# Latent attention's input projection: one four-byte product against three products of rounded halves

## What was changed

Each `mla_in` chunk takes two ring places: ScalarE rounds it into the second (`mla_high`), VectorE leaves the remainder in the first (`mla_low`). Tokens are written rounded into `whi_xa`, with their remainders in `x2lo`; for these, the exact tokens are formed once more (ScalarE `xf6` for the context, VectorE `x2f` for the tokens). TensorE runs three products in place of one. The first two roundings of weights after chunk 0 stand in `norm(5)`, and the six modulation chunks and their products are dealt out anew.

```diff
+                def input_halves(i):
+                    no = take_both("mla_in", i)
+                    eng.wait_ge(vector_done, step("mlow", i))
+                    return tiles(low[:, (no + 1) % RING, :], 256), tiles(low[:, no % RING, :], 256)
...
+                def unit(n, both):
+                    (hi, lo), at = both, slice(P * (n % 2), P * (n % 2) + P)
                     for k in range(KT):
-                        mm(o, w[:, k, P * (n % 2):P * (n % 2) + P], xa[:, k, cs], k == 0, k == KT - 1)
+                        mm(bank(n % 6), hi[:, k, at], whi_xa[:, k, :], k == 0, False)
+                        mm(bank(n % 6), lo[:, k, at], whi_xa[:, k, :], False, False)
+                        mm(bank(n % 6), hi[:, k, at], x2lo[:, k, :], False, k == KT - 1)
...
-        LATE_AT = (0, 1, 2, 3, 4, 5, 6)
+        LATE_AT = {2: (0,), 3: (1, 2), 4: (3, 4), 5: (5,)}
...
                 for i in range(3):
-                    w = tiles(take("mla_in", i), 256)
-                    early.append((w, held[0]))
-                    ada(i)
+                    both = input_halves(i)
+                    early.append((both, held[0]))
                     if i == 2:
+                        ada(i)
                         eng.wait_ge(scalar_done, step("ve", 5))
                     for n in (2 * i, 2 * i + 1):
-                        unit(n, w, CS)
-                    if i == 0:
+                        with_high(n, both, CS)
+                    if i == 1:
                         for t in range(KT):
                             eng.wait_ge(*step_of("sqx", t // 4))
                             mm(bank(6, 256, 512), ones, sq_x[:, t], t == 0, t == KT - 1)
...
+                for n in range(6):
+                    with_low(n, early[n // 2][0], CS)
                 for i in range(3):
-                    w, held[0] = early[i]
-                    mine = held[0]
-                    for n in (2 * i, 2 * i + 1):
-                        unit(n, w, XS)
-                        held[0] = mine
+                    both, held[0] = early[i]
+                    pair = (2 * i, 2 * i + 1)
+                    for n in pair:
+                        with_high(n, both, XS)
+                    for n in pair:
+                        with_low(n, both, XS)
                         ended(n)
...
 # ScalarE
+            def mla_high(i):
+                n = found["chunk_no", "mla_in", i][1]
+                eng.wait_ge(landed[n % RING], loads(n))
+                eng.wait_ge(*step_of("chunk", n + 1 - RING))
+                act(low[:, (n + 1) % RING, :], ring[:, n % RING, :], ACT.Copy, "mround", i).then_inc(scalar_done, 1)
             def norm(m):
...
                     eng.wait_ge(tensor_done, step("ms2c"))
                     log_mean(rs_c[:, :], bank(7, 256, 512), D, EPS)
                     root(rs_c[:, :], "rsc")
+                    mla_high(1)
+                    mla_high(2)
...
             def mla():
+                for t in range(KT):
+                    act(x3[:, t, CS], x3[:, t, CS], ACT.Identity, "xf6", t, scale=x[:, t, 1:2], bias=md[:, t, 1:2]).then_inc(scalar_done, 1)
...
                 for n in range(6, 14):
                     gate_out(n)
+                    if n in (7, 9):
+                        mla_high(5 + (n - 7) // 2)
...
 # VectorE
+            def mla_low(i):
+                n = found["chunk_no", "mla_in", i][1]
+                eng.wait_ge(scalar_done, step("mround", i))
+                tt(low[:, n % RING, :], ring[:, n % RING, :], low[:, (n + 1) % RING, :].bitcast(F32), SUB, "mlow", i).then_inc(vector_done, 1)
             def norm(m):
...
+                else:
+                    mla_low(1)
+                    mla_low(2)
...
                 eng.wait_ge(tensor_done, step("accb", m, 0))
...
             def mla():
...
-                for c in range(4, 6):
+                mla_low(5)
+                for c in range(2, 5):
                     mod_part(*LATE_MODS[c])
+                mla_low(6)
+                mod_part(*LATE_MODS[5])
```

More of the change, by code:

```diff
@@ L128, in build @@
         xlo = nc.alloc_sbuf_tensor_at("xlo", [P, KT, T], F32R, offset=wk_at + 4 * (NEW + KT * T))
+        x2lo = nc.alloc_sbuf_tensor_at("x2lo", [P, KT, 2 * T], F32R, offset=wk_at + 4 * NEW)
         hhi = nc.alloc_sbuf_tensor_at("hhi", [P, 4, T], F32R, offset=wk_at + 4 * (SCR + 8960))
@@ L264, in build @@
         sq_c, sq_x = tiles(W(0, 2048), 256), tiles(W(2048, 2048), 256)
-        cq_sq = W(18944, 2560)
+        cq_sq = W(4096, 2560)
+        x2f = tiles(W(2048, 2048), 256)
         k_rot, q_rot = table("neg_t"), table("neg_q")
@@ L836, in mla, with with_high, with_low @@
                 state = {}
-                def unit(n, w, cs, first=True, named=True):
-                    for k in range(KT):
[L841 to L845, removed]
-                        mm(o, w[:, k, P * (n % 2):P * (n % 2) + P], xa[:, k, cs], k == 0, k == KT - 1)
+                def input_halves(i):
+                    no = take_both("mla_in", i)
+                    eng.wait_ge(vector_done, step("mlow", i))
+                    return tiles(low[:, (no + 1) % RING, :], 256), tiles(low[:, no % RING, :], 256)
+                def with_high(n, both, cs):
+                    (hi, lo), at = both, slice(P * (n % 2), P * (n % 2) + P)
+                    o = bank(n % 6, cs.start, cs.stop)
+                    for k in range(KT):
+                        if n == 0:
+                            eng.wait_ge(scalar_done, step("xc6" if cs == CS else "xx6", k))
+                        mm(o, hi[:, k, at], whi_xa[:, k, cs], k == 0, False, free=True)
+                        mm(o, lo[:, k, at], whi_xa[:, k, cs], False, False, free=True)
+                def with_low(n, both, cs):
+                    hi, at = both[0], slice(P * (n % 2), P * (n % 2) + P)
+                    for k in range(KT):
+                        if n == 0:
+                            eng.wait_ge(vector_done, step("xlc6" if cs == CS else "xlx6", k // 4))
+                        mm(bank(n % 6, cs.start, cs.stop), hi[:, k, at], x2lo[:, k, cs], False, k == KT - 1, free=True)
+                def unit(n, both):
+                    (hi, lo), at = both, slice(P * (n % 2), P * (n % 2) + P)
+                    for k in range(KT):
+                        mm(bank(n % 6), hi[:, k, at], whi_xa[:, k, :], k == 0, False)
+                        mm(bank(n % 6), lo[:, k, at], whi_xa[:, k, :], False, False)
+                        mm(bank(n % 6), hi[:, k, at], x2lo[:, k, :], False, k == KT - 1)
                 def ended(n):
@@ L857, in ada @@
                 def ada(i):
-                    if i == 0:
+                    if i == 2:
                         leave("cond2", 2)
-                    for c in range(LATE_AT[i], LATE_AT[i + 1]):
+                    for c in LATE_AT[i]:
                         leave("ada", *LATE_MODS[c])
@@ L1010, in mla @@
                             eng.wait_ge(*step_of("in2_read", m, n - 6))
-                        unit(n, w, slice(0, 512))
+                        unit(n, both)
                         held[0] = mine
@@ L1482, in context @@
                     eng.wait_ge(vector_done, step("xnc", half))
-                    act(xa[:, t, CS], tiles(xn2, 512)[:, t, CS], ACT.Identity, "xc6", t, scale=x[:, t, 1:2], bias=md[:, t, 1:2]).then_inc(scalar_done, 1)
+                    act(whi_xa[:, t, CS], tiles(xn2, 512)[:, t, CS], ACT.Identity, "xc6", t, scale=x[:, t, 1:2], bias=md[:, t, 1:2]).then_inc(scalar_done, 1)
+            def mla_high(i):
[3 more added lines that the diff above has]
+                act(low[:, (n + 1) % RING, :], ring[:, n % RING, :], ACT.Copy, "mround", i).then_inc(scalar_done, 1)
             def norm(m):
@@ L1546, in ffn @@
                         act(tiles(ff_cen, 256), res[:, :, CS], ACT.Square, "sqc").then_inc(scalar_done, 1)
+                    if m == 5 and kind == "w13" and j == 20:
+                        mla_high(0)
                 norm(m)
@@ L1712, in mla @@
                     eng.wait_ge(vector_done, step("xn6", t))
-                    act(xa[:, t, XS], x3[:, t, XS], ACT.Identity, "xx6", t, scale=x[:, t, 0:1], bias=md[:, t, 0:1]).then_inc(scalar_done, 1)
+                    act(whi_xa[:, t, XS], x3[:, t, XS], ACT.Identity, "xx6", t, scale=x[:, t, 0:1], bias=md[:, t, 0:1]).then_inc(scalar_done, 1)
                 conditions(2)
@@ L1759, in mla @@
                     found["in2_read", m, n] = found["cqsq", n]
-                eng.wait_ge(vector_done, step("kr"))
-                act(k_h[64:96, :, :], over(k_rot[64:96, :], 8), ACT.Copy, "k_rope").then_inc(scalar_done, 1)
+                    if n == 2:
+                        mla_high(3)
                 for i in range(2):
@@ L1764, in mla @@
                     log_mean(rs2[:, 512 * i:512 * i + 512], bank(6), (384, 256)[i], EPS, "cqe", i)
+                    if i == 0:
+                        mla_high(4)
+                        eng.wait_ge(vector_done, step("kr"))
```

(24 more changed lines are left out.)

## The program it belongs to

```python
def mla_mixer(hc, hx, row, col, w_in, q_norm_g, w_uq, kv_norm_g, w_ukv, w_out):
    def project(h, rotate):
        cq, ckv, kr, gate = split_last(h @ w_in, (MLA_Q_RANK, MLA_KV_RANK, MLA_ROPE, MLA_WIDTH))   # 384, 256, 32, 1024
        q = (rms_norm(cq, q_norm_g) @ w_uq).reshape(b, n, MLA_HEADS, MLA_NOPE + MLA_ROPE)
        kv = (rms_norm(ckv, kv_norm_g) @ w_ukv).reshape(b, n, MLA_HEADS, MLA_NOPE + MLA_V)
        ...
    qc, kc, vc, gc = project(hc, False)
    qx, kx, vx, gx = project(hx, True)
    ...
```

## Baseline

| what | value |
|---|---|
| median of 3 runs | 1795.12 us (1794.66 to 1795.53) |
| the profiled execution: its time, its span | 1795.45 us, 1793.6 us |
| busy TensorE, VectorE, ScalarE | 1707.1 us (95%), 1286.5 us (72%), 749.5 us (42%) |
| granted TensorE clock, mean | 0.99 |
| waits of ScalarE on TensorE, all lines together the largest (one line: L1406 on L343) | 401.7 us |
| VectorE's modulation product, L2000, `ring<-ring,cond,cols`, mean of 144 | 1278 ns |
| a 1 MB load of the stream, issue to landing, median of 302 | 6.1 us |

### Its profile

How to read it: one execution, slowest core, us unless ns; L and a number is a source line. 1 busy time by engine, 2 the same in 40 slices (tenths; PEclk the granted TensorE clock), 3 DMA queues, 4 the chain that set the end, 5 groups by cost and what they waited for, 6 DMA issues and landing times. The chain is left out here.

```text
span 1793.6 us, 30064 instructions
## 1 busy us (share of the span) xinstructions
PE 1707.1 (95%) x12816; PEld 1493.1 (83%) x12816; DVE 1286.5 (72%) x1938; ACT 749.5 (42%) x974; POOL 6.3 (0%) x14
## 2 busy tenths in 40 slices
PE   2999989999999999998899999999999999999998
PEld 2999979877999989998898789999754556747898
DVE  7876887855877778997877567987552778556744
ACT  2433375333633373434652355342432445324354
POOL 0000000000000000000000000000000000000000
PEclk9999999999999999999999999999999999999999
DMA  9877535342577738883455336776152010251102
GB/s 390 346 278 281 210 118 224 144 187 116 204 292 272 314 119 336 320 314 111 154 212 192 138 141 252 274 285 225 63 204 84 1 47 1 110 230 48 48 25 94
DMA packets 48805, 331.87 MB, mean 185 GB/s; under 512 B 5257, under 2 KB 8481, under 8 KB 9377
## 3 DMA queue, kind: packets, MB, share of 16 engines
q1 hardware_dynamic: 47808, 326.79, 47.9%
q0 software_dynamic: 864, 3.17, 0.7%
HBM read 328.87 MB, written 1.07 MB: 184 GB/s over the span
## 5 line engine op out<-in xcount | busy, mean ns | idle before, releaser
L343 PE MATMUL ps<-xhi,low 128*128 128x256 f32 x2048 | 501.5, 285 | 4.2 <-ACT xhi L1406 4.2
L343 PEld LDWEIGHTS ps<-xhi,low 128*128 128x128 f32 x2048 | 362.5, 192 | 6.0 <-ACT xhi L1406 5.4
L343 PE MATMUL ps<-xhi,whi_wk 128*128 128x256 f32 x1072 | 297.8, 287 | 39.7 <-ACT xhi L1406 38.9
L343 PE MATMUL ps<-xlo,whi_wk 128*128 128x256 f32 x1072 | 290.6, 280 | 0.0
L1406 ACT ACTIVATE wk<-ps 128x256 f32<-128x256 f32 (+5 forms) x219 | 108.3, 502 | 428.8 <-PE ps L343 363.3
L343 PE MATMUL ps<-xa,ring 128*128 128x256 f32 (+1 forms) x1056 | 281.1, 424 | 5.2 <-DVE xa L1988 3.1
L1406 ACT ACTIVATE whi_wk<-ring 128x2048 fp32r<-128x2048 f32 x100 | 191.6, 1919 | 192.8 <-DMA ring<-in_stream_dram 146.0
L343 PEld LDWEIGHTS ps<-xa,ring 128*128 128x128 f32 x1056 | 197.7, 190 | 82.5 <-issue 51.4
L343 PEld LDWEIGHTS ps<-xhi,whi_wk 128*128 128x128 f32 x1072 | 202.7, 194 | 42.7 <-issue 41.0
L1985 DVE TENSOR_TENSOR low<-ring,whi_wk 128x2048 fp32r<-128x2048 f32 (+1 forms) x101 | 228.4, 2264 | 6.6 <-ACT whi_wk L1406 6.6
L343 PE MATMUL ps<-wk 64*64 64x64 f32 (+10 forms) x2712 | 210.3, 262 | 5.8 <-ACT wk L1406 4.3
(11 more groups left out here) (131 smaller groups left out, 2552.7 us busy)
## 6 DMA issues: line engine op xcount, KB each, us to landing
ring<-in_stream_dram SPq DMA_DIRECT2D x302, 1024.0 KB, 6.1
ring<-in_cond_dram SPq DMA_DIRECT2D x4, 1024.0 KB, 4.7
wk<-spread_dram POOLq DMA_DIRECT2D x4, 384.0 KB, 5.5
wk<-spread_dram POOLq DMA_DIRECT2D x2, 768.0 KB, 7.4
tab<-in_tab_dram SPq DMA_DIRECT2D x1, 1440.0 KB, 20.5
res<-in_xt_dram SPq DMA_DIRECT2D x1, 1024.0 KB, 17.5
res<-in_ct_dram SPq DMA_DIRECT2D x1, 1024.0 KB, 9.9
out_dram<-wk SPq DMA_DIRECT2D x4, 256.0 KB, 2.5
```

The source lines that it names most:

```text
L343: last[0] = nc.tensor.matmul(o, l, r, start=start, stop=stop, skip_group_check=free)
```

## Forecast, written ahead of the run

The prediction took TensorE to bound the stretch, VectorE and ScalarE having room: 21.2 us saved, minus 5.5 (norm), 0.7 (start) and 6.5 (ring), leaves 8.5 us less, 1787 us, range 1779 to 1793.5.

## Timing with the edit

New time over old: 1.0019, so close to no change.

The changed kernel takes 1799.73 us (median of 12 runs, 1797.90 to 1800.45), the kernel before, timed beside it, 1796.17 us (12 runs, 1794.54 to 1797.63): ratio 1.0019, 95% interval 1.0011 to 1.0027. It is slower by 3.6 us where 8.5 us less were forecast. The profiled execution took 1798.11 us, its span is 1796.2 us.

What follows compares the result with a forecast made beforehand.

Steps and rivals of the forecast that it cites:

- The gain of the products: Input projection: rounded products in place of 96 narrow and 64 wide four-byte matmuls remove 21.2 us of TensorE.
- The four-byte prices: Input projection: one four-byte matmul costs 0.432 us at 256 columns, 0.859 us at 512.
- The rounded ones: Input projection: three rounded products cost 0.349 us at 256 columns, 0.652 us at 512.
- The norm's delay: Norm before the projection: two subtractions ahead of its eight sums end them some 5.5 us later, and TensorE idles.
- The start: Start of the projection: TensorE outruns ScalarE's context tokens, about 0.7 us.
- The stall for the keys' weights: Weight ring: the third modulation chunk's place frees late; about 17 us against chunk 4's 10.4, a stall of 6.5 us.
- The way named as the strongest to a slower kernel: Projection: every later chunk's halves late too, four stalls of 6.5 us beside the norm's 5.5, about 1806 us; slower 0.07.

Runs made afterwards that it cites:

- two edits: Changed kernel with two roundings ahead of the norm's wait and the third modulation product ahead of chunk 5's subtraction: 1784.16 us, ratio to before 0.9928.
- all three edits: Those two reorderings in the changed kernel, plus each context tile sent through units 0 to 3 before the next: 1780.33 us, ratio to before 0.9910.

## Afterwards

### Why the prediction was wrong

The main cause of the measured 3.6 us: three products of rounded halves save 17.6 us of TensorE here, where 21.2 were forecast, and the new schedule gives back 19.4 in three places: about 14.4 as waits, and about 5 because the granted clock falls in each of them, which the prediction put at nothing. That the saving is there was shown by repairing the schedule alone, with all products kept: with two roundings moved ahead of a wait, one modulation product moved ahead of a subtraction, and the context tiles sent through four units at a time, the kernel took 1780.3 us beside 1796.8 of the kernel before, 16.4 us less.

- **The gain of the products, put at 21.2 us, is 17.6.** The four-byte prices (0.432 and 0.859 us) held. The rounded ones were mis-sized: three wide ones cost 0.695 us, not 0.652, three narrow ones 0.358 (0.120 + 0.120 + 0.118), not 0.349. The error was dividing a window by its count of instructions: 23 wide products overlap 5 us, but the starts are 0.232 us apart, in the changed kernel as in the output projection of the kernel before, where it could have been read. With 0.859 - 0.695 = 0.164 us over 64 wide matmuls and 0.432 - 0.358 = 0.074 over 96 narrow ones the gain is 10.5 + 7.1 = 17.6 us.
- **The norm's delay, put at 5.5 us, was right as a wait and too small as a cost.** VectorE subtracts two weight chunks ahead of the norm's sums, and TensorE idles 5.80 us instead of 0.39. What was left out: the clock then falls (0.59 and 0.73 of full speed in the next windows), and TensorE's own sums take 3.78 us instead of 1.99. Together 7.2 us. Moving the two roundings ahead of ScalarE's wait took 7.3 us off; the same delay, put into the kernel before on scratch, showed the same gap and the same slow sums, and the kernel took 6.0 us longer (95% interval 4.9 to 9.3), with the four-byte products untouched.
- **The start, put at 0.7 us, cost 2.8.** The first 64 products take 11.75 us where 64 x 0.120 = 7.7 would do, 4.1 us lost; the first 16 four-byte matmuls had taken 8.15 us where 6.9 would do, 1.2 us lost. ScalarE delivers a token tile about every 0.5 us; a four-byte product filled 0.43 of it, two rounded ones fill 0.24. TensorE is then half empty behind an already thin norm, and the clock falls: to 0.79 and 0.86 in two windows of 5 us, which makes 1.7 of the 2.8 us. This is a separate cost: with the norm's delay removed the clock still fell, to 0.55. With each tile sent through four units, eight products per tile, the same products took 7.74 us at full clock in the traced execution, and the kernel 1780.3 us where it had taken 1784.2 with the other two edits alone (each against the kernel before beside it: 16.4 and 12.2 us less).
- **The stall for the keys' weights, put at 6.5 us, cost 9.4.** The mechanism was right: moving the modulation product that holds their ring place ahead of a subtraction took 9.5 us off and left 0.9 us of the wait. Two sizes were off. A modulation chunk here is four products of 1.28 us, one for each of two conditions and two halves, not two: 5.1 us. So load, rounding, subtraction, products and load are 4.8 + 1.9 + 2.3 + 5.1 + 4.9 = 19.0 us, not 17, counted from the issue of chunk 5's load at 1325.86, and chunk 4's two units cover 11.1 of them (16 x 0.695), not 10.4: 7.9 us, against a gap of 7.86 in the trace. And behind the gap the clock is low again: the first three triples take 1.42, 1.28 and 0.94 us where 0.695 is the pace, 1.5 us more.
- **The sum.** 17.6 - 7.2 - 2.8 - 9.4 = -1.8 us, so 1.8 us slower. Between the two traces the same stretch, from the root in the norm (1248.84 before, 1248.10 after) to the first products behind the projection's last unit (1376.76 and 1378.09), is 2.1 us longer; the other 0.3 us of it, and what the medians (3.6 us apart) show beyond the stretch, are not assigned. Against the forecast of 8.5 us less, the parts are the products' gain (3.6 us), the norm (1.7, all of it the clock), the start (2.1), and the stall with the slow products behind it (2.9).

The way named as the strongest to a slower kernel, all four later chunks arriving late, did not happen: chunks 3, 4 and 6 were ready in time, and only one gap stands in the projection.

What the clock reacts to was told apart only in so far as the order of the first products decides, in one traced execution of each order; the kernel with all three edits still waits 1.15 us before unit 10, and nothing was tried against that.

### What to carry to other kernels

When matmuls get cheaper, the work that feeds them becomes a larger share of the same stretch: price not only the wait but also the matmuls behind it, which may run at half clock. Send each late tile through several output units (four here), so that the engine is full from the first tile on. In a ring, follow every load to the reader that frees its place: the one late reader, not the work added, set the only stall of the projection.

### What the runs showed of the hardware

TensorE's granted clock fell without a long idle gap: with the two edits its longest waits between the norm's sums and the first products were 1.45 and 1.22 us, and the window from 1265 to 1270 stands at 0.50, which is 1.2 of 2.4 GHz; the next window stands at 0.83 and the one from 1275 at 1.00. The kernel before had the same waits (1.45 and 1.22 us) and stayed at 1.00. The busy time in the profile does not tell the two apart ahead of the fall: 3.17 and 3.78 of 5 us with the two edits from 1255 to 1265, 3.55 and 3.18 before; so what sets it off stays open beyond the order of the products. The Trainium skill, "TensorE: Matmul & The Clock Gate", section "What's actually happening", has the clock at one of two levels, set by "how busy the PE has been recently"; the traces agree as far as the two levels go, with windows at 0.50 and at 1.00 and windows in between that hold some of each; how busy the engine has to be, no run here shows.

Products of 512 columns with a new weight tile each start 0.232 us apart at a clock of 1.00, in the projection and in the output projection of the kernel before alike; at 256 columns they start 0.118 to 0.120 us apart in the projection, so twice the columns cost a little less than twice the time.
